# Delta rule: chunk 0 of one head group inside the last unit of the gate projection, and another order of ScalarE's work

## The diff under test

Seven groups of TensorE work of chunk 0, group 0 (x5, turned values, y5, query scores, x6, turned keys, y6) move in between the products of the last `gatea` unit, on banks 4, 5 and 7. ScalarE's copies, values and decays for them come ahead of the last Tanh, behind a table load; its last Silu work moves one unit ahead. The block inverse is solved three units sooner, and what was cleared and placed behind the gates is for group 0 cleared and placed before the last unit. In the chunks, the state product `s` and the squares of the output move from part 6 to part 0 of the next chunk, the decay from part 0 to part 2, the `eg` exponential from part 3 to part 4. Chunk 0 has no `eg` now. The table with the logarithm is loaded at chunk 1.

```diff
-        gdn_order = []
-        for n in range(STEPS * TILES + LAG):
+        gdn_order = [(0, 0, 5), (0, 1, 1), (0, 1, 2), (0, 0, 6), (0, 1, 3)]
+        for n in range(STEPS, STEPS * TILES + LAG):
             if n < STEPS * TILES:
                 gdn_order.append((n // STEPS, 0, n % STEPS))
-            if n >= LAG:
-                gdn_order.append(((n - LAG) // STEPS, 1, (n - LAG) % STEPS))
+            gdn_order.append(((n - LAG) // STEPS, 1, (n - LAG) % STEPS))
+        gate_last, gates_kept = COUNT["gatea"] - 1, COUNT["gatea"] - 3
+
+        def inverse_bank(t):
+            return 4 if t == (0, 0) else 4 * t[1]
+
+        def value_bank(t):
+            return inverse_bank(t) + 1
+
+        def query_bank(t):
+            return 7 if t == (0, 0) else 4 * t[1] + 2
...
+                        if beside is not None:
+                            beside(j, k)
...
+                def first_solve(t):
+
+                    c, g = t
+                    b, at, t5 = inverse_bank(t), scores[2 * c + g], gdn_work[g]["t5"][c % 2]
+                    claim(b)
+                    pe.wait_ge(gpsimd_out, gpsimd_at.find("t5", t))
+                    four(b, lambda hh: at[:, hh, BLOCK:], lambda hh: t5[:, hh, :], 3 * BLOCK, 64).then_inc(tensor_out, tensor_at.next("x5", t))
+                    reader[b] = (SCALAR, ("x5", t))
+
+                def first_turn(t):
+
+                    c, g = t
+                    b, u, x5 = inverse_bank(t), gdn_work[g]["u"][c % 2], halves_of(t)[0]
+                    claim(b)
+                    pe.wait_ge(gpsimd_out, gpsimd_at.find("blocks", t))
+                    four(b, lambda hh: u[:, hh, BLOCK:], lambda hh: x5[:, hh, :], 3 * BLOCK, 64).then_inc(tensor_out, tensor_at.next("y5", t))
+                    reader[b] = (VECTOR, ("y5", t))
...
+                def beside_gate(j, k):
+
+                    t, cs = (0, 0), slice(0, P)
+                    if j == gate_last:
+                        if k == 0:
+                            first_solve(t)
+                            turned_values(t, cs)
+                        elif k == 2:
+                            first_turn(t)
+                            query_scores(t, cs)
+                        elif k == 4:
+                            second_solve(t)
+                            turned_keys(t, cs)
+                        elif k == 6:
+                            second_turn(t)
+
+                run_units("gatea", SCALAR, beside=beside_gate)
...
                     if part == 0:
-                        if c == 0:
-                            turned_values(t, cs)
+                        if c:
+                            claim(b + 2)
+                            pe.wait_ge(vector_out, vector_at.find("kd", (c - 1, g)))
+                            four(b + 2, lambda hh: G["kd"][:, hh, :], lambda hh: G["vn"][c - 1][:, hh, :]).then_inc(tensor_out, tensor_at.next("s", (c - 1, g)))
+                            reader[b + 2] = (VECTOR, ("s", (c - 1, g)))
...
                         m.then_inc(tensor_out, tensor_at.next("o", t))
                         reader[b + 1] = (SCALAR, ("sq", t)) if c < TILES - 1 else (VECTOR, ("og", t))
-                        if c < TILES - 1:
-                            claim(b + 2)
-                            pe.wait_ge(vector_out, vector_at.find("kd", t))
-                            four(b + 2, lambda hh: G["kd"][:, hh, :], lambda hh: G["vn"][c][:, hh, :]).then_inc(tensor_out, tensor_at.next("s", t))
...
+                def decay_of(t):
+
+                    c, g = t
+                    if c:
+                        act.wait_ge(gpsimd_out, gpsimd_at.find("causal", t))
+                    else:
+                        act.wait_ge(vector_out, vector_at.find("causal", t))
+                    decay(gdn_work[g]["gam"], c, g, "gam", t)
...
                 act.wait_ge(vector_out, vector_at.find("halves"))
                 for j in range(DC):
                     split_units(FIRST["gatea"] + j + AHEAD)
-                    A(z2[:, j, :], z2[:, j, :], ACT.Silu).then_inc(scalar_out, scalar_at.next("z2", j))
-                    act.wait_ge(vector_out, vector_at.find("read", "gqkv", 16 + j))
-                    A(gv[:, j, :], gv[:, j, :], ACT.Silu).then_inc(scalar_out, scalar_at.next("gqkv", 16 + j))
+                    for x in (j, j + 1) if j == gate_last - 1 else (j,) if j < gate_last else ():
+                        A(z2[:, x, :], z2[:, x, :], ACT.Silu).then_inc(scalar_out, scalar_at.next("z2", x))
+                        act.wait_ge(vector_out, vector_at.find("read", "gqkv", 16 + x))
+                        A(gv[:, x, :], gv[:, x, :], ACT.Silu).then_inc(scalar_out, scalar_at.next("gqkv", 16 + x))
+                    if j == gate_last:
+                        act.preload_act_table_set("exp_and_others")
+                        first_copies((0, 0))
+                        strong_values((0, 0))
+                        decay_of((0, 0))
+                        second_copy((0, 0))
+                        inverse_copy((0, 0))
                     unit_done("gatea", j)
                     act.wait_ge(vector_out, vector_at.find("score", 7))
                     if j >= 2:
                         act.wait_ge(vector_out, vector_at.find("gated", j - 2))
                     A(gate_high[:, j % 2, :], bank_of("gatea", j)[:], ACT.Tanh, bias=small[:, 216 + j:217 + j], scale=0.5).then_inc(scalar_out, scalar_at.next("read", "gatea", j))
 
-                act.preload_act_table_set("natural_log_exp_and_others")
-                act.wait_ge(vector_out, vector_at.find("solved", BLOCK - 2))
...
                 for c, g, part in gdn_order:
                     t, b, G = (c, g), 4 * g, gdn_work[g]
-                    u = G["u"][c % 2]
                     if part == 0:
-                        if c:
-                            decay_of(t)
+                        if t == (1, 0):
+                            act.preload_act_table_set("natural_log_exp_and_others")
+                        output_squares(c - 1, g)
                     elif part == 1:
-                        act.wait_ge(tensor_out, tensor_at.find("x5", t))
-                        if c == 0:
-                            act.wait_ge(gpsimd_out, gpsimd_at.find("cleared", g))
-                        A(G["x5"][32:64, :, 0:32], tile(b)[0:32, :, 0:32], ACT.Copy).then_inc(scalar_out, scalar_at.next())
-                        A(G["x5"][96:128, :, 32:64], tile(b)[64:96, :, 32:64], ACT.Copy).then_inc(scalar_out, scalar_at.next("x5", t))
-                        if c == 0:
-                            act.wait_ge(vector_out, vector_at.find("gated", DC - 1))
-                            decay_of(t)
-                        act.wait_ge(tensor_out, tensor_at.find("vt", t))
-                        for hh in range(4):
-                            A(G["vb"][:, hh, :], tile(b + 1)[:, hh, :], ACT.Copy, scale=gate_column(3, c, g, hh)).then_inc(scalar_out, scalar_at.next("vb", t))
-                    elif part == 3:
-                        act.wait_ge(tensor_out, tensor_at.find("x6", t))
-                        A(G["x6"][64:128, :, :], tile(b)[0:64, :, 0:64], ACT.Copy).then_inc(scalar_out, scalar_at.next("x6", t))
-                        act.wait_ge(decay_sem[g], 16 * (c + 1))
-                        if c:
-                            act.wait_ge(tensor_out, tensor_at.find("o", (c - 1, g)))
-                        A(G["eg"], decay_rows[g], ACT.Exp).then_inc(scalar_out, scalar_at.next("eg", t))
+                        first_copies(t)
+                        strong_values(t)
+                    elif part == 2:
+                        decay_of(t)
                         if c:
                             inverse_root(c - 1, g)
+                    elif part == 3:
+                        second_copy(t)
                         if t == (TILES - 1, 1):
                             split_tile(0)
                     elif part == 4:
-                        act.wait_ge(tensor_out, tensor_at.find("y6", t))
-                        A(u[0:64, :, 64:128], tile(b)[0:64, :, 0:64], ACT.Copy).then_inc(scalar_out, scalar_at.next("y6", t))
-                        if c == TILES - 1:
-                            act.wait_ge(gpsimd_out, gpsimd_at.find("placed", (TILES - 1, 1)))
-                        elif c:
-                            act.wait_ge(vector_out, vector_at.find("sq", (c - 1, g)))
-                        A(query_squares(c, g), outputs(c, g), ACT.Square).then_inc(scalar_out, scalar_at.next("qq", t))
+                        inverse_copy(t)
+                        if c:
+                            act.wait_ge(decay_sem[g], 16 * (c + 1))
+                            act.wait_ge(tensor_out, tensor_at.find("o", (c - 1, g)))
+                            A(G["eg"], decay_rows[g], ACT.Exp).then_inc(scalar_out, scalar_at.next("eg", t))
+                        squared_queries(t)
                     elif part == 5:
```

(153 more changed lines are left out.)

163 lines of the change are left out of this document (76 added, 87 removed).

## The computation

```python
qkv = jax.nn.silu(causal_dwconv_2(g_qkv, gdn_conv_w[l]))          # gq, gk, gv
A = jnp.where(strict, jnp.einsum("bnhid,bnhjd->bnhij", kb, kc) * gamma, 0.0)
T = lax.linalg.triangular_solve(A + eye, eye, left_side=True, lower=True)
att = jnp.einsum("bnhid,bnhjd->bnhij", qc, kc) * gamma
...
def step(state, inp):
    u_i, w_i, qg_i, kd_i, att_i, dl_i = inp
    v_new = u_i - jnp.einsum("bhcd,bhde->bhce", w_i, state)
    o = jnp.einsum("bhcd,bhde->bhce", qg_i, state) + jnp.einsum("bhij,bhje->bhie", att_i, v_new)
    state = state * dl_i[..., None, None] + jnp.einsum("bhcd,bhce->bhde", kd_i, v_new)
...
o_gdn = rmsnorm(o_gdn, gdn_norm_g[l]) * jax.nn.silu(z)
mixed = jax.nn.sigmoid(gate_a + gb[:D_MODEL]) * o_gdn + jax.nn.sigmoid(gate_b + gb[D_MODEL:]) * o_dsa
h = h + jnp.einsum("bse,ed->bsd", mixed, w_out[l])
```

## Baseline

| what | us |
| --- | --- |
| median of three runs | 2155.97 |
| lowest, highest | 2153.41, 2157.52 |
| profiled execution, its own time | 2157.08 |
| profiled execution, span | 2155.3 |
| PE busy | 2111.6 (98%) |
| DVE busy | 1272.2 (59%) |
| ACT busy | 921.3 (43%) |
| POOL busy | 122.1 (6%) |

### One profiled run, no edit

The page is one execution under the profiler, slowest core; times in us unless marked ns, Lnnn a source line. Parts: engine busy times, 40 slices in busy tenths (PEclk is TensorE's granted clock), DMA queues, the critical chain, the costliest instruction groups (busy, mean ns, idle before and its releaser), DMA issues.

```text
span 2155.3 us, 26277 instructions
## 1 busy us (share of the span) xinstructions
PE 2111.6 (98%) x10388; PEld 1719.0 (80%) x10388; DVE 1272.2 (59%) x1970; ACT 921.3 (43%) x1550; POOL 122.1 (6%) x171
## 2 busy tenths in 40 slices
PE   9999999999999999999999999999997899999998
PEld 7866788888888658888888878887886778888887
DVE  6446485555437767655543849555775756555634
ACT  4135553334326456333342643354544545333421
POOL 0000040000000003200000000000123300000000
PEclk9999999999999999999999999999998999999999
DMA  5312223333323213333333322202431023323332
GB/s 205 96 59 79 69 88 98 98 98 117 98 78 107 70 30 121 95 97 98 117 98 98 118 79 89 88 31 88 158 107 59 21 79 108 98 98 96 114 95 77
DMA packets 54649, 200.32 MB, mean 93 GB/s; under 512 B 6072, under 2 KB 6136, under 8 KB 53504
## 3 DMA queue, kind: packets, MB, share of 16 engines
q1 hardware_dynamic: 54528, 198.65, 28.5%
HBM read 194.38 MB, written 4.24 MB: 92 GB/s over the span
## 4 chain that ended last, share of the span: by engine, by line
PE 90%; DVE 4%; ACT 4%; issue 1%; DMA 1%; POOL 0%; SPq 0%; ACTq 0%; DVEq 0%; POOLq 0%
PE bank L463 27%; PE bank L465 26%; PE bank L464 26%; PE bank L1027 2%; PE bank L750 1%; PE bank L731 1%; ACT arena L1282 1%; DMA ring<-stream 1%; DVE small L1936 1%; PE bank L767 1%; PE bank L678 1%; DVE xs L1931 0%; PE bank L822 0%; ACT whi L1177 0%; PE bank L997 0%
## 5 line engine op out<-in xcount | busy, mean ns | idle before, releaser
L463 PE MATMUL bank<-xs,whi 128*128 128x512 f32 (+2 forms) x1992 | 769.2, 386 | 7.2 <-DVE xs L1931 2.9
L465 PE MATMUL bank<-xs,wlo 128*128 128x512 f32 (+2 forms) x1992 | 749.6, 376 | 0.0
L464 PE MATMUL bank<-xs,whi 128*128 128x512 f32 (+2 forms) x1992 | 749.4, 376 | 0.0
L1910 DVE TENSOR_TENSOR wlo<-ring,whi 128x1024 fp32r<-128x1024 f32 x333 | 417.0, 1253 | 293.9 <-ACT whi L1177 293.6
L1177 ACT ACTIVATE whi<-ring 128x1024 fp32r<-128x1024 f32 x333 | 350.2, 1053 | 260.3 <-DMA ring<-stream 260.2
L463 PEld LDWEIGHTS bank<-xs,whi 128*128 128x128 f32 x1992 | 375.1, 188 | 91.5 <-issue 12.5
L465 PEld LDWEIGHTS bank<-xs,wlo 128*128 128x128 f32 x1992 | 374.9, 188 | 69.2
L464 PEld LDWEIGHTS bank<-xs,whi 128*128 128x128 f32 x1992 | 375.3, 188 | 67.2 <-issue 2.9
L463 PE MATMUL bank<-whi,xs 128*128 128x512 f32 (+1 forms) x808 | 314.6, 389 | 1.2 <-issue 0.7
L464 PE MATMUL bank<-wlo,xs 128*128 128x512 f32 (+1 forms) x808 | 311.4, 385 | 0.0
L465 PE MATMUL bank<-whi,xs 128*128 128x512 f32 (+1 forms) x808 | 311.4, 385 | 0.0
(11 more groups left out here) (362 smaller groups left out, 1726.4 us busy)
## 6 DMA issues: line engine op xcount, KB each, us to landing
ring<-stream SPq DMA_DIRECT2D x333, 512.0 KB, 3.5
arena<-gains SPq DMA_DIRECT2D x5, 1024.0 KB, 5.8
arena<-gate_rows SPq DMA_DIRECT2D x16, 256.0 KB, 3.3
arena<-xt SPq DMA_DIRECT2D x4, 512.0 KB, 6.1
arena<-xn SPq DMA_DIRECT2D x1, 2048.0 KB, 8.0
kept<-arena SPq DMA_DIRECT2D x1, 2048.0 KB, 7.2
arena<-factor_rows SPq DMA_DIRECT2D x8, 256.0 KB, 4.6
arena<-kept SPq DMA_DIRECT2D x1, 2048.0 KB, 8.0
```

The source lines that it names most:

```text
L463: nc.tensor.matmul(out, ah, bh, start=first, stop=False)
L464: nc.tensor.matmul(out, ah, bl, start=False, stop=False)
L465: return nc.tensor.matmul(out, al, bh, start=False, stop=last)
L1910: V.tensor_tensor(wlo[:, v % SLOTS, :], ring[:, v % SLOTS, :], whi[:, v % SLOTS, :], ALU.subtract).then_inc(wlo_done, 1)
```

## A guess before measuring

TensorE was taken as the limit nearly everywhere but behind the gate projection. Saving 12.5 us there, with 1.3 us for a second table load and a microsecond at most for ScalarE's order, was put at 11.5 us: 2144.5 us, range 2139 to 2150.5.

## Measured

The kernel now needs 1.0% less time.

| what | before | after |
| --- | --- | --- |
| median | 2156.26 us (4 runs) | 2134.2 us (4 runs, 2133.46 to 2134.66) |
| ratio, 95% interval | | 0.990 (0.9887 to 0.9912) |
| profiled execution, span | 2155.3 | 2132.5 |
| granted clock, mean | 0.993 | 0.998 |

The kernel is 22 us faster. The forecast was 2144.5 with a range of 2139 to 2150.5: the right direction, half of the size.

A forecast was written before the change was run, and what follows sets the result against it.

The forecast's parts named there:

- The first chunk: Last gate product to end of chunk 0's first state product, 25.7 us: would end at 1650.5 against 1663, saving 12.5 us.
- Inside the unit: Last gate unit: the seven moved products add 4.1 us, and TensorE waits about 1.3 us there for the table load.
- behind it 7.8 us were forecast: Behind the last gate unit: nine groups up to chunk 0's state product, 6.3 us, with perhaps 1.5 us of waits.
- the place inside the unit: Last gate unit: seven products put inside it, when clearing and solving are already done, shorten the 25.7 us step.
- The step that failed: Chunks: ScalarE's new order, decay later and squares in the next chunk, should cost or give a microsecond at most.
- strongest way to the other side: ScalarE blocks in last unit and chunk 1 on exponentials awaiting GpSimd; 3.5 us lost in each of four chunks: 2158 us.
- The table load: Chunk 1: ScalarE gets a second table load, costing 1.3 us.

## Afterwards

### Why the kernel gained 22 us where 11.5 were forecast

The main cause of the measured outcome has two parts. 10.7 us come from preparing and starting chunk 0 early (with the old order of work in chunks 1 to 3 the kernel took 2145.3 us, against 2156.0 before). 11.1 us (2145.3 against 2134.2) come from the new order in chunks 1 to 3, in which no short ScalarE copy that TensorE needs stands behind work that waits for VectorE or GpSimd. These shares hold for the order in which the two were added; a kernel with the new order of the chunks and chunk 0 in its old place was not run.

**The first chunk.** The prediction took the way from the last product of the gate projection to the end of the first state product of chunk 0, 25.7 us, for a chain of small products, copies and GpSimd clearing, and let it shrink by 12.5 us. That held: counted from the start of the last gate unit to the start of that state product it went from 30.0 to 17.5 us. Its terms nearly held. Inside the unit 4.1 us of work and 1.3 us of waits were forecast, which is 10.9 us with the unit's own 5.45, and it took 11.8; behind it 7.8 us were forecast and 7.1 measured. The two misses all but cancel.

**Where that gain comes from** is less the place inside the unit than was argued. With the same seven groups directly behind the unit, all else as changed, the kernel took 2135.5 us, 1.3 more than the 2134.2. What is left is that the block inverse is solved, and the space cleared and filled, before the last unit rather than behind it, and that ScalarE has the copies ahead of the last Tanh; which of these counts for how much was not measured. The trace of before points at GpSimd: ScalarE's decay stood for 8.45 us in front of the mask that GpSimd adds only behind its clearing and placing, and TensorE waited for the ScalarE work behind it.

```profile
1648.33 1.28 ACT L1639 ACTIVATE arena<-arena,small 128x128 f32<-128x128 f32 x4 [8.45 <-POOL arena L1819]
```

The window behind it (length, busy PE, PEld, DVE, ACT, POOL; clock, DMA):

```profile
1650.00:1660.00 10.00, 9.17 (x50) 8.28 (x50) 2.08 (x4) 5.63 (x18) 4.72 (x16) 0.50 0.11 28
```

Before, TensorE was busy for 0.86 us of the 10 between 1640 and 1650, while GpSimd cleared, placed and added masks for 8.8, and then worked on at a granted clock of 0.50 from 1650 to 1660. After, it has 9.7 us of work in the first of these windows, and the clock is 1.00 in both.

**The step that failed** is the one on the chunks: the new order of ScalarE "should cost or give a microsecond at most". It gave 11.1 us by the medians above. The stretch of chunks 1 to 3, from the output product of chunk 0, group 1, to that of chunk 3, group 1, went from 69.8 us before to 66.4 with the old order kept and 59.6 with the new one. The trace of before had what was missed, but in rows that the prediction did not ask for: TensorE waited 6.3 us, seven times, for ScalarE's copy of x6 (the third of the four products that join the inverse), and 3.3 us, six times, for the logarithm of the norm's root. The prediction put no row behind this term of its sum. ScalarE is busy for 43% of the span and has time to spare; it did not have the copy that TensorE needed first in its list.

That the kernel with the old order took 2145.3 us, nearly the forecast of 2144.5, is no proof of the forecast: there the first state product also came some 13 us earlier, but about 7 us of that were lost at chunk 1, where ScalarE stood in front of GpSimd's mask and the clock fell, and the stretch of the chunks, in which no gain was forecast, took 3.4 us less than before.

**What the 11.1 us are.** The order does two different things.

- It takes TensorE's waits out of the chunks. With the squares, the state product, the roots and the exponential `eg` all in their old places the kernel took 2142.1 us, 7.9 more than changed, and the waits for the x6 copy and for the logarithm were both back, 9.5 us in all. With the squares and the state product alone in their old places it took 2136.4, with the roots and `eg` alone 2135.5, so 2.2 and 1.3 more; these two are within the spread of the runs. The trace shows one reason why the two cost more together: where the state product stands between the products x6 and y6, the logarithm is done before TensorE needs its bank, so late roots cost no wait except in the last group; where it doesn't, they cost 0.55 us in each of six groups, on top of up to 1.81 for the copy. With the squares alone back, all of TensorE's waits in the stretch of the chunks come to 6.3 us against 2.9 in the changed kernel, as waits for VectorE are gone, and the stretch is only 2.7 us longer.
- It keeps the moved chunk from running into GpSimd. With the decay alone back at the head of the chunk the kernel took 2140.2 us, 6.0 more: ScalarE stood for 4.62 us in front of the mask of chunk 1, which GpSimd came to only after its clearing and placing, TensorE waited 5.63 us behind both, and its granted clock was 0.81 and 0.85 in the two windows of 10 us there. The kernel before did not pay this, for its chunk 1 came later (its mask was ready at 1663.5, its decay began at 1664.8). The prediction named this as its strongest way to the other side. In the changed kernel it did not come, as the decay stands behind the strong values and waits 0.43 us; without that step of the order it was real.

The 7.9 and the 6.0 add up to more than 11.1, so the two overlap; by how much in which stage was not measured.

**The table load** was counted as 1.3 us lost at chunk 1. It cost nothing that the trace shows: it runs at 1651.53 while TensorE works through the state product and the next groups without a wait. Going by the Trainium skill ("ScalarE: Activation LUTs", Table sets), exp and tanh share a set, so the Tanh behind the exponential needs no load of its own; the trace agrees, with none between the load at 1635.18 and that at 1651.53.

**The clock** in the chunks was not in the sum. In the profiled execution of before it fell twice there, to 0.63 from 1676 to 1680 and to 0.58 from 1701 to 1705, an estimated 3.2 us; after it stayed at 1.00. That is most of the gap of 3.7 us in the stretch of the chunks between the kernel before and the one with squares and roots in their old places (69.8 against 66.1), which had nearly the same waits.

### What to carry to other kernels

An engine that is 43% busy can still set the pace when its list has a wait ahead of a 0.4 us copy. Before forecasting what a new order is worth, add up the main engine's waits by the line that ended them (9.6 us here), and look at the clock beside them (3.2 us here); a term put at nothing needs a row behind it. Start a stage earlier only with a look at what the other engines must have ready by then; the operation that asks for it should stand as late in its own list as its user allows. And don't take the sum of single reversals for the whole: here the two that cost 2.2 and 1.3 us alone, near the spread of the runs, cost 7.9 together.

### What was not expected of the hardware

The same waits of TensorE did not have the same effect on its clock. Before, a wait of 1.81 us and one of 0.55 in front of 1676.05 were followed by a granted clock of 0.63; in the kernel with squares and roots back the same two waits at the same place of the program (1662.82 and 1664.05) were followed by 1.00 in both windows from 1660 to 1680. With the seven groups behind the unit the clock was 0.84 from 1660 to 1670, where a wait of 1.65 us lies ahead of it. What decides it stays open; "TensorE: Matmul & The Clock Gate" in the Trainium skill (What's actually happening) says that the clock follows how busy TensorE has been, and that the same kernel can show it differently from run to run, which fits these traces without proving it.

ScalarE's table load took 1.28 us and the next copy began 0.01 us behind it (1635.18 + 1.28 to 1636.47). The Trainium skill's "ScalarE: Activation LUTs" (What ACT_TABLE_LOAD costs) has the same 1283 ns and some 1.38 us more for a drain; no such time stands in front of or behind the load here, and the measurement decides.
